# An attention head loop: the sample rows' projection stands behind the third projection tile instead of behind the values product

## The chip, the cores and the metric

The kernel runs on one core of one Trainium2 chip. The metric is the device time of one execution in microseconds (us); the time of a kernel is the median of its runs. A core has TensorE (PE in the profile, its weight loads PEld), VectorE (DVE), ScalarE (ACT), GpSimd (POOL) and SyncE (SP), which issues most of the DMA transfers. Each engine works through its own queue in program order and waits on semaphores for the others.

## The reference, cut to what matters

Two layers are computed for a prompt of 512 rows and for 8 sample rows of one token each. The change touches only the first layer, attention over 8 heads of width 128, and there only the input projection and what is done with it:

```python
def attention_layer(x, q_pos0, k_past, v_past, norm_g, w_in, q_g, k_g, w_out):
    h = rmsnorm(x, norm_g)
    q, k, v, g = jnp.split(h @ w_in, 4, axis=-1)          # (1024, 4 * 8 * 128)
    pos = q_pos0 + jnp.arange(T)
    q = rope(rmsnorm(q.reshape(B, T, A_HEADS, A_HEAD_DIM), q_g), pos)
    k = rope(rmsnorm(k.reshape(B, T, A_HEADS, A_HEAD_DIM), k_g), pos)
    o = moba_attention(q, k_all, v_all, q_pos0).reshape(B, T, A_WIDTH)
    return x + (o * jax.nn.silu(g)) @ w_out, k, v
```

The prompt's attention of a head (scores, softmax, values) follows its projection. The sample rows attend to a paged cache, in a later stage of the kernel.

## The kernel before, in words

The kernel is a series of stages, separated by a barrier of all engines. The first large one, `build_attention`, works head by head; the change is in it. All orders are written out by hand, engine by engine, and semaphore counts tie them together.

For each head the weights of q, k, v and gate (1024 x 512) are loaded by SP into `w` (in the trace `w_in`), in two buffers. ACT casts them in four pieces to `w_hi` (line 325), POOL subtracts in four pieces to get the rest `w_lo` (line 450), and PE projects the four prompt tiles of 128 rows with three reduced-precision products per slice of 128: high by high, low by high, high by low (`project`, line 625, 24 matmuls a tile into `pj`). The 8 sample rows are projected in full fp32 directly from `w`: `samples`, line 613, 8 matmuls into four quadrants of one PSUM bank `pj_s`, shown as 16 records. ACT copies this bank out (line 341) and DVE adds the quadrants (lines 495 to 497).

The loop is a software pipeline. In `step(h)` PE projects head h+1 (`n(0)` to `n(3)`, one call for each tile), while it transposes the probabilities of head h-1 (line 642), multiplies them with the values (`values`, line 657, into `o_ps`), projects the sample rows of head h+2, transposes q, k and gate of head h (`turn_group(h, j, 0)` to `2`, line 637), and computes head h's scores (line 649). The sample projection stands in the steps of heads 0 to 5: for heads 6 and 7 there is no head h+2. The values product and the transposed probabilities are absent in step 0.

The order of ACT in a step, without its first copies, is: casts 0 and 1 of head h+2's weights, `take_proj` of tiles 0 and 1 (line 335, `raw`), `take_tr` of q, k, gate (lines 355 and 358), cast 2, `take_proj` of tile 2, the two first exponentials, `take_smp` (line 341), cast 3, `take_proj` of tile 3, the last exponentials. In it the first `take_proj` of a step waits for the values product:

```python
                if t == 0:
                    need(act, o_ready, h - 1)
```

Two transposed groups share two PSUM banks in turn, so that group 2 (the gate) waits until ACT has taken group 0 (q):

```python
                need(pe, tr_taken, 7 * h + g - 1)
```

POOL's subtraction of piece i waits for the cast and for the sample projection of that piece, which reads `w` too:

```python
                    pool.wait_ge(w_cast, 4 * h + i + 1)
                    pool.wait_ge(smp_proj, 4 * h + i + 1)
```

DVE's order in a step is: norm and rotation of head h (`norm_rope`, lines 525 to 539), the gate product (line 543, `sg`, for which the transposes of line 637 wait), the gated output of head h-1 (line 564), then for tiles 0 and 1 the mask, maximum and its scaling (lines 550 to 552), the reciprocal and the scaling of the probabilities (lines 557 and 558), the sum of the sample rows' quadrants, and the same softmax part for tiles 2 and 3.

Of the kernel before, what the change touches and what calls it, by code (L numbers as in the profile page):

```python
# [44 lines left out]
def need(eng, sem, value):  # L45

    if isinstance(value, int) and value <= 0:
        return
    eng.wait_ge(sem, value)
# [149 lines left out]
def build_attention(nc, c, io):  # L199

    with ExitStack() as ctx:
# [389 lines left out]
        def _(pe):  # L591
# [15 lines left out]
            def samples(h, j, turn):  # L607

                need(pe, smp_summed, h)
                for i in range(4):  # L610
                    pe.wait_ge(w_in[j][i], 32 * (turn + 1))
                    for k in (2 * i, 2 * i + 1):
                        last = nc.tensor.matmul(pjs[QUADS[k % 4], :], h_s[:, k, :],
                                                w[:, j, k, :, :].rearrange("p m d -> p (m d)"),
                                                start=(k < 4), stop=(k >= KT - 4))
                    last.then_inc(smp_proj, 1)

            def project(h, j, t):
                need(pe, raw_ready, NT * h + t - 1)
                for k in range(KT):  # L620
                    if t == 0 and k % 2 == 0:
                        pe.wait_ge(w_split, 4 * h + k // 2 + 1)
                    hi, lo = (a[:, k, t * P:(t + 1) * P] for a in (h_hi, h_lo))
                    for n, (a, b) in enumerate(((hi, w_hi), (lo, w_hi), (hi, w_lo))):
                        last = nc.tensor.matmul(pj[:, t % 2, :], a, b[:, j, k, :, :].rearrange("p m d -> p (m d)"),  # L625
                                                start=(k == 0 and n == 0), stop=(k == KT - 1 and n == 2))
                last.then_inc(proj, 1)

            def turn_group(h, j, g):
                need(pe, tr_taken, 7 * h + g - 1)  # L630
                bank = tr[:, (7 * j + g) % 2, :]
                if g < 3:
                    if g == 0:
                        pe.wait_ge(sg_ready, h + 1)
                    for t in range(NT):
                        src = sg[:, j, t, :] if g == 2 else qk[:, j, t, g, :]
                        last = nc.tensor.transpose(bank[:, t * P:(t + 1) * P], src, c.ident[:])
                else:
                    t = g - 3
                    pe.wait_ge(p_normed, NT * h + t + 1)  # L640
                    for k in range(t + 1):
                        last = nc.tensor.transpose(bank[:, k * P:(k + 1) * P], prob[:, t, k * P:(k + 1) * P], c.ident[:])
                last.then_inc(tr_ready, 1)

            def scores(h, t):
                if t == 0:
                    pe.wait_ge(tr_taken, 7 * h + 2)
                need(pe, p_exp, NT * h + t - 1)
                nc.tensor.matmul(sc[:, t % 2, 0:(t + 1) * P], qT[:, t * P:(t + 1) * P], kT[:, 0:(t + 1) * P],
                                 start=True, stop=True).then_inc(s_ready, 1)  # L650

            def values(h, j):


                pe.wait_ge(tr_taken, 7 * h + 7)
                for k in range(NT):
                    last = nc.tensor.matmul(ops[:, k * P:], raw[:, j, k, 2, :], probT[:, k, k * P:],
                                            start=(k == 0), stop=(k == NT - 1))
                last.then_inc(o_ready, 1)

            def step(h, j, with_next=True, next_turn=None):
                n = (lambda t: project(h + 1, 1 - j, t)) if with_next else (lambda t: None)
                later = not (isinstance(h, int) and h == 0)
                n(0)
                if later:
                    for g in range(3, 7):
                        turn_group(h - 1, 1 - j, g)
                n(1)
                if later:
                    values(h - 1, 1 - j)  # L670
                if next_turn is not None:
                    samples(h + 2, j, next_turn)
                for g in range(3):
                    turn_group(h, j, g)
                n(2)
                scores(h, 0)
                scores(h, 1)
                n(3)
                scores(h, 2)
                scores(h, 3)  # L680
# [5 lines left out]
            for t in range(NT):  # L686
# [6 lines left out]
                pe.wait_ge(h_done, 2 * (t + 1))  # L693
                project(0, 0, t)
            step(0, 0, next_turn=1)
            with pe.Fori(0, A_HEADS // 2 - 2) as i:
                step(2 * i + 1, 1, next_turn=i + 1)
                step(2 * i + 2, 0, next_turn=i + 2)
# [1636 lines left out]
```

## Time and profile before

| What | Value |
| --- | --- |
| time, median of 3 runs | 1200.29 us (1198.73 to 1202.17) |
| the profiled execution: its own time, its span | 1195.23 us, 1193.5 us |
| PE busy over the span | 1090.0 us, 91% |
| DVE, ACT, POOL busy over the span | 49%, 29%, 14% |
| granted TensorE clock, mean over the span | 0.961 of full speed |

The span is the time from the first to the last recorded instruction. Busy shares are means over all stages; the change acts in the first quarter of the span alone (the head steps lie between about 58 and 300 us), so what counts is what PE waits for there. Timeline rows give the start and the length of an instruction or of a run of equal ones, in us from the start of the span; on PE consecutive instructions overlap, so distances between starts tell more than lengths.

### The profile page before, as it was taken

The numbers are of one execution on the slowest core, as the hardware profiler recorded it, in microseconds if no ns is written. First come the engines' busy times: TensorE is split into PE (matmuls) and PEld (weight loads), VectorE is DVE, ScalarE is ACT, GpSimd is POOL, SyncE is SP. The second block draws the span as 40 slices with busy tenths as digits, with TensorE's granted clock in tenths as the row PEclk, the third lists the DMA queues.
The fourth block names the chain that finished last, engine by engine and source line by source line (L and its number), as shares of the span: only waits on it lengthen the run. The fifth ranks groups of instructions, "written<-read, shape, count | busy, mean of one in ns | idle before, by whom it ended". The sixth has DMA issues, their size and how long they took to land. (4 is left out here: it accounts for less than half of the span.)

```text
span 1193.5 us, 14731 instructions
## 1 busy us (share of the span) xinstructions
PE 1090.0 (91%) x4981; PEld 712.8 (60%) x4981; DVE 585.5 (49%) x996; ACT 341.6 (29%) x641; POOL 172.6 (14%) x148
## 2 busy tenths in 40 slices
PE   5899999996896599999599999999999999996998
PEld 3677777773343287777464477446844585443776
DVE  4655555556476345454333643463444544456332
ACT  4433444423000011111244314431333223422310
POOL 5433444311000000000210102010110101010000
PEclk9999999997898699999799999999999999997999
DMA  8232222322875444444338952698249931984211
GB/s 239 71 90 79 69 67 70 89 89 89 305 250 204 165 78 144 143 142 180 75 116 302 358 142 91 221 338 226 90 134 333 306 82 40 317 322 151 71 71 72
DMA packets 140524, 191.57 MB, mean 161 GB/s; under 512 B 28482, under 2 KB 81586, under 8 KB 138902
## 3 DMA queue, kind: packets, MB, share of 16 engines
q1 hardware_dynamic: 112790, 156.25, 40.3%
q0 software_dynamic: 5808, 24.35, 6.3%
q10 hardware_dynamic: 21872, 10.28, 3.1%
q8 instruction: 31, 0.51, 0.2%
q14 instruction: 23, 0.19, 0.0%
HBM read 135.73 MB, written 55.24 MB: 160 GB/s over the span
## 5 line engine op out<-in xcount | busy, mean ns | idle before, releaser
L1800 DVE SCALAR_TENSOR_TENSOR state<-state,s_all,outer 128x1024 f32<-128x1024 f32 x64 | 81.3, 1283 | 104.0 <-DMA state<-in_state_C 76.0
L1989 PE MATMUL tok_ps<-w_og,hT 128*128 128x512 f32 (+1 forms) x320 | 121.5, 598 | 0.0
L1312 PE MATMUL xm_ps<-hT,shared 128*128 128x260 f32 x512 | 118.3, 390 | 1.5 <-PEq L111 1.2
L625 PE MATMUL pj<-w_hi_a,h_hi_a 128*128 128x512 f32 x256 | 106.5, 416 | 5.8 <-POOL w_lo_a L450 5.8
L1312 PEld LDWEIGHTS xm_ps<-hT,shared 128*128 128x128 f32 x512 | 97.5, 193 | 22.3 <-issue 5.5
L1660 ACT ACTIVATE outer<-v_bcast,k_cols 128x512 f32<-128x512 f32 x128 | 81.8, 710 | 86.7 <-DMA v_bcast<-keep_v_rows 86.7
L625 PE MATMUL pj<-w_lo_a,h_hi_a 128*128 128x512 f32 x256 | 101.2, 395 | 0.0
L625 PE MATMUL pj<-w_hi_a,h_lo 128*128 128x512 f32 x256 | 100.8, 394 | 0.0
L450 POOL TENSOR_TENSOR w_lo_a<-w_in,w_hi_a 128x1024 fp32r<-128x1024 f32 x32 | 77.9, 2458 | 88.8 <-ACT w_hi_a L325 49.6
L1989 PEld LDWEIGHTS tok_ps<-w_og,hT 128*128 128x128 f32 (+1 forms) x320 | 48.7, 169 | 70.1 <-issue 63.8
L1923 PE MATMUL col_ps<-hT,shared 128*128 128x260 f32 x384 | 86.7, 384 | 0.0
L1923 PEld LDWEIGHTS col_ps<-hT,shared 128*128 128x128 f32 x384 | 72.0, 190 | 13.2 <-issue 2.6
L927 PE MATMUL out_ps<-w_in,oT 128*128 128x512 f32 (+1 forms) x160 | 64.8, 684 | 6.1 <-DVE x L854 3.8
L625 PEld LDWEIGHTS pj<-w_hi_a,h_hi_a 128*128 128x128 f32 x256 | 48.1, 188 | 20.3 <-POOL w_lo_a L450 8.0
L2019 PE MATMUL tok_ps<-v_m,shared 128*128 128x512 f32 x128 | 59.0, 604 | 0.8 <-DVE og L1824 0.8
L625 PEld LDWEIGHTS pj<-w_hi_a,h_lo 128*128 128x128 f32 x256 | 48.2, 188 | 11.7 <-issue 1.4
L625 PEld LDWEIGHTS pj<-w_lo_a,h_hi_a 128*128 128x128 f32 x256 | 48.0, 188 | 11.3
L2221 PE MATMUL y_ps<-w_hi,g_hi 128*128 128x512 f32 x128 | 50.4, 394 | 2.2 <-DVE g_lo L2178 1.8
L927 PEld LDWEIGHTS out_ps<-w_in,oT 128*128 128x128 f32 (+1 forms) x160 | 26.4, 184 | 43.1 <-issue 38.0
L2221 PE MATMUL y_ps<-w_hi,g_lo 128*128 128x512 f32 x128 | 49.9, 390 | 0.0
L2221 PE MATMUL y_ps<-w_lo,g_hi 128*128 128x512 f32 x128 | 49.8, 389 | 0.0
L335 ACT ACTIVATE raw<-pj,x_r 128x512 f32<-128x512 f32 x32 | 21.3, 686 | 96.3 <-PE pj L625 66.0
(273 smaller groups left out, 1607.5 us busy)
## 6 DMA issues: line engine op xcount, KB each, us to landing
state<-in_state_C SPq DMA_DIRECT2D x64, 512.0 KB, 5.6
out_C_sample<-state SPq DMA_DIRECT2D x64, 512.0 KB, 6.2
w_in<-in_a_w_in SPq DMA_DIRECT2D x64, 256.0 KB, 4.0
shared<-in_m_w_in SPq DMA_DIRECT2D x10, 1024.0 KB, 6.2
kv_cache<-in_cache_k SPq DMA_DIRECT2D x16, 512.0 KB, 4.7
kv_cache<-in_cache_v SPq DMA_DIRECT2D x16, 512.0 KB, 5.4
w_og<-in_m_w_in POOLq DMA_DIRECT2D x4, 2048.0 KB, 11.8
v_bcast<-keep_v_rows SPq DMA_DIRECT2D x32, 256.0 KB, 5.9
```

The costliest lines, as they stand in the source:

```text
L335: nc.scalar.activation(raw[:, j, t, :, :].rearrange("p m d -> p (m d)"), pj[:, t % 2, :], ACT.Copy, scale=x_r[:, t:t + 1]).then_inc(raw_re ...
L450: nc.gpsimd.tensor_tensor(w_lo[:, j, k], w[:, j, k], w_hi[:, j, k].bitcast(F32), ALU.subtract).then_inc(w_split, 1)
L625: last = nc.tensor.matmul(pj[:, t % 2, :], a, b[:, j, k, :, :].rearrange("p m d -> p (m d)"), start=(k == 0 and n == 0), stop=(k == KT - 1 ...
L927: last = nc.tensor.matmul(out_ps[out, g % 2, :], c.oT[:, h, t * P:t * P + p], wo[:, h, n * 512:(n + 1) * 512], start=(h < sums), stop=(h > ...
L1312: last = nc.tensor.matmul(xm_ps[:, 2 * (f % 2) + s, 0:HALF], w[:, f // 2, k, (f % 2) * P:(f % 2 + 1) * P], c.hT[:, k, s * HALF:(s + 1) * H ...
L1660: last = nc.scalar.activation(outer[:, g, d, :], vb[:, b % 2, :], ACT.Copy, scale=kc[:, 2 * g + d, b:b + 1])
L1800: nc.vector.scalar_tensor_tensor(out=state[:, k % 4], in0=state[:, k % 4], scalar=s_all[:, 0, ds(h, 1), b], in1=outer[:, g], op0=ALU.mult, ...
L1923: last = nc.tensor.matmul(col_ps[:, u % 4, 0:HALF], wz[:, f % 2, k, :], c.hT[:, k, s * HALF:(s + 1) * HALF], start=(k == 0), stop=(k == KT ...
L1989: last = nc.tensor.matmul(tok_ps[out, u % 2, :], c.hT[:, k, t * P:t * P + p], wg[:, k, :], start=(k < sums), stop=(k >= KT - sums))
L2019: last = nc.tensor.matmul(tok_ps[:, u % 2, :], kd[:, s, d * P:(d + 1) * P], v[:, s, :], start=(s == 0), stop=(s == NT - 1))
L2221: last = nc.tensor.matmul(ps[:, bank(n, t), :], a, b, start=(first_f and f == 0 and k == 0), stop=(last_f and f == HALF_F - 1 and k == 2))
```

## The change

In `step`, the call of the sample rows' projection moves from behind the values product to behind the third tile of the next head's projection, ahead of the first scores. Nothing else changes: the same instructions with the same waits, on every engine; only PE's order differs.

```diff
                 n(1)
                 if later:
                     values(h - 1, 1 - j)
-                if next_turn is not None:
-                    samples(h + 2, j, next_turn)
                 for g in range(3):
                     turn_group(h, j, g)
                 n(2)
+                if next_turn is not None:
+                    samples(h + 2, j, next_turn)
                 scores(h, 0)
                 scores(h, 1)
                 n(3)
```

On PE, in the step of head 5, this is the piece between the values product (`o_ps`) and the transposes of q (`norm_ps_a<-ident,qk`); a minus marks what stood there before:

```order
 L657 MATMUL o_ps<-shared,raw 128x256
 L657 MATMUL o_ps<-shared,raw 128x128
-L613 MATMUL pj_s<-w_in,h_s 8x512 [waits w_in1_0,smp_summed]
-L613 MATMUL pj_s<-w_in,h_s 8x512
-L613 MATMUL pj_s<-w_in,h_s 8x512 [waits w_in1_1]
-L613 MATMUL pj_s<-w_in,h_s 8x512
...
-L613 MATMUL pj_s<-w_in,h_s 8x512 [waits w_in1_3]
 L637 MATMUL norm_ps_a<-ident,qk 128x128 [waits sg_ready,tr_taken]
 L637 MATMUL norm_ps_a<-ident,qk 128x128 x3
```

The eight matmuls of the sample rows are gone from this place, with their waits for the four weight pieces, and the first transpose, which waits for `sg_ready` and `tr_taken`, follows the values product directly.

On PE again, the same step, between the last matmuls of the third projection tile (`pj`) and the first scores (`sc`); a plus marks what is new:

```order
 L625 MATMUL pj<-w_hi_a,h_lo 128x512
 L625 MATMUL pj<-w_lo_a,h_hi_a 128x512
+L613 MATMUL pj_s<-w_in,h_s 8x512 [waits w_in1_0,smp_summed]
+L613 MATMUL pj_s<-w_in,h_s 8x512
+L613 MATMUL pj_s<-w_in,h_s 8x512 [waits w_in1_1]
+L613 MATMUL pj_s<-w_in,h_s 8x512
...
+L613 MATMUL pj_s<-w_in,h_s 8x512 [waits w_in1_3]
 L649 MATMUL sc<-kT,qT 128x128 [waits p_exp,tr_taken]
 L649 MATMUL sc<-kT,qT 128x256 [waits p_exp]
```

The eight matmuls stand here now, with the same waits, and the two scores that were directly behind the projection tile come after them.

## Rows read from the trace of the kernel before

**Rows 1.** One head step: length, busy of PE, PEld, DVE, ACT, POOL, granted clock, DMA.

```profile
183.90:216.00 32.10, 31.72 (x154) 23.67 (x153) 18.62 (x34) 13.56 (x27) 13.06 (x6) 1.00 0.31 84
```

**Rows 2.** Timeline of PE, one head step: start, length, instruction, [idle before <-releaser].

```profile
189.56 2.32 PE L657 MATMUL o_ps<-shared,raw 128*128 128x512 f32 x8
191.81 1.90 PE L613 MATMUL pj_s<-w_in,h_s 128*8 128x512 f32 x16
193.65 1.09 PE L637 MATMUL norm_ps_a<-ident,qk 128*128 128x128 f32 x8
194.98 0.66 PE L637 MATMUL norm_ps_a<-ident,sg 128*128 128x128 f32 x4 [0.24 <-ACT qT L355]
...
201.03 0.82 PE L649 MATMUL sc<-kT,qT 128*128 128x128 f32 x4
...
208.34 0.79 PE L625 MATMUL pj<-w_hi_a,h_hi_a 128*128 128x512 f32 x1
...
214.31 1.61 PE L642 MATMUL norm_ps_a<-ident,shared 128*128 128x128 f32 x10
...
223.58 1.90 PE L613 MATMUL pj_s<-w_in,h_s 128*8 128x512 f32 x16
```

**Rows 3.** Timeline of PE, the step for head 6, which has no sample projection.

```profile
253.16 2.32 PE L657 MATMUL o_ps<-shared,raw 128*128 128x512 f32 x8
...
257.31 0.66 PE L637 MATMUL norm_ps_a<-ident,sg 128*128 128x128 f32 x4 [0.96 <-ACT qT L355]
```

**Rows 4.** Timeline of ACT in the same two steps.

```profile
192.00 1.26 ACT L335 ACTIVATE raw<-pj,x_r 128x512 f32<-128x512 f32 x2 [4.74 <-PE o_ps L657]
194.34 0.58 ACT L355 COPY qT<-norm_ps_a 128x512 f32<-128x512 f32 x1 [1.08 <-PE norm_ps_a L637]
...
255.52 1.26 ACT L335 ACTIVATE raw<-pj,x_r 128x512 f32<-128x512 f32 x2 [6.49 <-PE o_ps L657]
256.67 0.58 ACT L355 COPY qT<-norm_ps_a 128x512 f32<-128x512 f32 x1
```

**Rows 5.** Timeline of PE, then ACT, in the first step (head 0).

```profile
63.33 0.40 PE L625 MATMUL pj<-w_hi_a,h_lo 128*128 128x512 f32 x1
63.56 0.40 PE L625 MATMUL pj<-w_lo_a,h_hi_a 128*128 128x512 f32 x1
63.89 1.90 PE L613 MATMUL pj_s<-w_in,h_s 128*8 128x512 f32 x16
...
64.00 0.69 ACT L335 ACTIVATE raw<-pj,x_r 128x512 f32<-128x512 f32 x1 [4.93 <-PE pj L625]
```

**Rows 6.** Timeline of POOL in the step of rows 2.

```profile
193.00 7.08 POOL L450 TENSOR_TENSOR w_lo_a<-w_in,w_hi_a 128x1024 fp32r<-128x1024 f32 x3 [6.46 <-PE pj_s L613]
205.25 2.40 POOL L450 TENSOR_TENSOR w_lo_a<-w_in,w_hi_a 128x1024 fp32r<-128x1024 f32 x1 [5.17 <-ACT w_hi_a L325]
```

**Rows 7.** Timeline of DVE in the step of rows 2.

```profile
202.11 0.15 DVE L552 TENSOR_SCALAR nmax<-nmax 128x1 f32<-128x1 f32 x1
...
203.26 0.29 DVE L558 TENSOR_SCALAR shared<-shared,rinv 128x128 f32<-128x128 f32 x1
...
203.99 0.35 DVE L558 TENSOR_SCALAR shared<-shared,rinv 128x256 f32<-128x256 f32 x1
...
208.09 0.30 DVE L550 TENSOR_TENSOR sc<-sc,causal 128x128 f32<-128x128 f32 x1 [1.60 <-PE sc L649]
...
211.37 0.49 DVE L558 TENSOR_SCALAR shared<-shared,rinv 128x512 f32<-128x512 f32 x1
...
221.14 0.82 DVE L543 SCALAR_TENSOR_TENSOR sg<-th,raw 128x640 f32<-128x640 f32 x1
```

**Rows 8.** Timeline of POOL, then DVE, where both worked from SBUF.

```profile
52.96 3.67 POOL L450 TENSOR_TENSOR w_lo_a<-w_in,w_hi_a 128x1024 fp32r<-128x1024 f32 x1
...
54.34 2.98 DVE L531 TENSOR_TENSOR rot<-raw,sin_g 128x640 f32<-128x640 f32 x1
```

**Rows 9.** Line 528 by source: durations ns min/median/max, first and last start.

```profile
L528 DVE TENSOR_SCALAR qk_ss<-qk_ss x8: 171/173/700, 52.3 to 277.1; 128x10 f32<-128x10 f32 x8
```

## The prediction

> **What bounds the kernel now.** I read the busy time of one head step first, then PE's timeline in it, then those of the engines that PE waits for. A step is 32.10 us long and PE is busy for 31.72 of them, at the full granted clock of 1.00, which is the 2.4 GHz level [rows 1]. So in this stage PE sets the pace: a change pays or costs what it does to PE's own queue. Less than 0.4 us of a step is idle. The page's list of groups shows the same stage only as a mean; the timeline shows where the idle time is. The step has one repeated wait between the values product and the second projection tile after it: the gate's transposes (line 637, `sg`) wait 0.24 us for ACT's copy of q, `qT` [rows 2]. The sample projection stands just ahead of these transposes, from 191.81 to 193.65, 1.84 us, and the reader should see what it covers: ACT begins the two `raw` copies only when the values product has ended (192.00) and could not take q before they are done, 1.15 us later [rows 4].
>
> **What the change does on PE.** It removes nothing and adds no instruction; the eight matmuls, their waits, and no DMA, move past twelve transposes and one projection tile. Two places count.
>
> At the old place the cover goes. The trace holds this case already: the step for head 6 has no sample projection. From the start of the values product to the start of the gate's transposes it takes 257.31 - 253.16 = 4.15 us, with an idle 0.96 us for `qT` [rows 3]; with the sample projection it takes 194.98 - 189.56 = 5.42 us [rows 2]. ACT shows why: the `raw` copies start at 255.52 and `qT` right behind them at 256.67, without any idle time, where before the change in the other step ACT had 1.08 us to spare [rows 4]. So taking away 1.84 us of PE work shortens this stretch by only 5.42 - 4.15 = 1.27 us.
>
> At the new place the work costs all of its length. Behind a projection tile the first sample matmul starts 0.33 us after the start of the last projection matmul [rows 5]; the projection matmuls before it are 0.23 us apart, so 0.10 us are lost there, and then 1.84 us. Sum for a step: 1.84 + 0.10 - 1.27 = 0.67 us lost. There are five such steps (heads 1 to 5): 3.35 us. The bounds are 0.57 (no 0.10 us at the entry) and 0.8 us (a slower exit into the scores, whose weight load is then in the open), 2.9 to 4 us together.
>
> Step 0 has no values product, and `raw` is copied at 64.00, when the transposes may begin (63.8); the distance from the start of the transposes to that of the gate's stays the same, since the samples move from 63.89 to the new place whole [rows 5]. Only the 0.1 us at the entry is left: sum 3.45 us.
>
> **What is late next: POOL.** The subtractions wait for the sample projection. Before, POOL starts the first at 193.00, 1.19 us behind the first sample matmul, three take 7.08 us, and the fourth waits for its cast until 205.25 [rows 6]. I now count in the times of rows 2 with the scores at 201.03 kept in place: the samples stand from 199.19, POOL starts at 200.38, and four in a row at 2.36 us end near 209.8. The next head's first tile starts at 208.34 and wants the pieces one by one, each six matmuls (1.4 us) after the other: the third at 211.2, the fourth at 212.6 [rows 2]. They are ready at about 207.5 and 209.8. That wait stays hidden with more than 2 us to spare.
>
> **What is late next: DVE.** Before, three of four subtractions ran where DVE had no SBUF work; now they all run beside the softmax of tiles 0 and 1. Where both read SBUF, one holds up the other: a scaling of 10 elements (line 528) took 0.70 us once instead of 0.173 and ended when a subtraction ended and the next began, at 53.0 [rows 8, 9]; the rotation of line 531 takes 2.98 us, though line 543 of the same size takes 0.82 [rows 7, 8]; one subtraction takes 3.67 us instead of 2.4 [rows 6, 8]. In each case one instruction waited out the other. Applied to the new place: the scaling of the probabilities (line 558) at 203.26 meets the second subtraction, which ends at 205.1, and the next (ready at 205.5) meets the third, which ends near 207.5. Then the sample sum, 2.1 us as before (from the end of line 558 at 204.34 to the idle time at 206.49), ends at 209.8, and the mask of tile 2 starts there instead of at 208.09, where it had 1.60 us of idle time ahead of it [rows 7]. DVE is 1.7 us late. Who waits for it? The transposes of the probabilities start at 214.31 [rows 2]; the last scaling of tile 3 ended at 211.9 and now ends at 213.6 [rows 7]. Covered. The gate product `sg` ended at 221.96 and now ends at 223.7 [rows 7], while the values product ends at 223.58 [rows 2], and the transposes could now start there. They start 0.15 to 0.2 us late, but the gate's transposes wait anyway for `qT`, which ACT can't take before 1.34 us behind the values product (192.00 - 191.81, and 1.15) [rows 2, 4], and ACT's copy needs the first transposes to start only 0.69 us ahead of it (194.34 - 193.65) [rows 2, 4]. So 0.65 us of lateness are free. Value taken: nothing. If the cover fails, see the second rival.
>
> **The sum.** +3.45 us, against the profiled execution's span of 1193.5 us and its own time of 1195.23. Nothing later absorbs it, since PE's heads are followed by a barrier. On the median of the runs: 1200.29 + 3.4 = 1203.7 us, 0.28% slower. The profiled execution is 5 us below that median, so the difference is what I forecast, more than the level.
>
> **Rivals.**
> First, *the cover was not needed*. If ACT took q before its `raw` copies, or these were quick enough, the samples would only be shifted, and the 0.24 us wait could even go. Six steps with 0.24 us give a gain of 1.4 us: 1198.9. More can't be had: all idle time of a step is 0.38 us [rows 1], 2.3 us in six steps. The trace of head 6's step speaks against it. A plain zero (1200.3) is a milder form. Chance 0.12 together.
>
> Second, *DVE and POOL collide more than I counted*. The point that decides is the small scaling of line 552, 128 x 1, at 202.11, and once more behind the mask of tile 1 [rows 7]: if it waits for subtractions too, the first costs 0.6 us, the second meets the second subtraction, the probabilities' scalings meet the third and the fourth, and DVE is free at 209.9 instead of 207.7. The sample sum ends at 212.1, the mask of tile 2 is 4.0 us late, `sg` ends at 226.0. The transposes of q then start 2.4 us behind the values product, the gate's 1.33 us after them (194.98 - 193.65) at 3.75 us, where `qT` alone would have let them start at 1.34 + 0.64 = 1.98 (194.98 - 194.34 for the last step): 1.8 us more in each of six steps, 10.8 us in all, 1214.5 us. For it: a 10-element scaling did wait [rows 9]. Against it: the 128 x 1 form has never met a subtraction in this trace. Between the two ends lies any further lateness over the free 0.45 us. Chance 0.17, with all milder forms above 1206.
> The Trainium skill, page "VectorE: DVE Perf Modes", section "Mode 2×_2P", says that a one-source operation takes the second port only when the outermost dimension longer than one is even; 128 x 1 has no such dimension, so by that rule line 552 never waits and the time is 1203.7, not 1214.5. No row of this trace tests it. The page "SBUF — State Buffer", section "Who interferes with whom", calls the shared ports an exclusive lock, held for a whole instruction; the 2.98 us of line 531 agree [rows 8], and it is the rule that speaks against this change.
>
> Third, *POOL becomes late for PE*. Its fourth subtraction would have to slip by 2.8 us; with the collisions above it ends at 209.9 to 210, so only a late cast could do it (cast 3 follows the first exponentials, 1 us). Price, 1 us in six steps: 1210. Chance 0.04.
>
> **How the numbers follow.** Main case 0.67, rivals 0.12, 0.17, 0.04. About 0.3% (3.6 us) is what a measurement of this kernel can tell from no change, and my 3.4 us stand just below it; the spread of 3.4 us between the three runs before blurs it further. The main case therefore splits into 0.36 within and 0.31 slower. The first rival gives 0.09 within and 0.03 faster, the others 0.02 within and 0.19 slower. Sum: faster 0.03, same 0.47, slower 0.50. The range goes from 1200.5, where most of the first rival is left out, to 1209.5, which holds the milder half of the second; about 2 in 10 are outside.
>
> **What would show it.** In the profile of the changed kernel, in the steps of heads 1 to 5: the gate's transposes wait about 0.95 us for `qT` instead of 0.24, and ACT takes q right behind its `raw` copies; the step is 0.67 us longer; the samples stand behind the last matmul of the third tile with a gap near 0.1 us. POOL's four subtractions form one block beside DVE's softmax; line 558 for tiles 0 and 1 shows 1.8 to 2.2 us instead of 0.29 and 0.35, line 552 still 0.15; the idle time ahead of the mask of tile 2 is gone, and no PE wait names `w_lo` in these steps. I am wrong if line 552 is stretched, if the transposes of q (`norm_ps_a<-ident,qk`) wait for `sg` by more than 0.6 us, if the transposes of the probabilities wait for DVE, or if PE's step length doesn't change.

## The result, and the profile after

The changed kernel took 1203.21 us (median of 14 runs, 1200.28 to 1209.18), the kernel before in the same comparison 1200.57 us. One slow run of the kernel before (1420.51 us) is left out of the ratio; without it that kernel's median is 1200.29 us, 2.9 us below the changed kernel's. The ratio is 1.0038, with a 95% interval of 1.0024 to 1.0052: slower by 2.9 to 6.2 us, so the distance of the medians lies at the lower end of the interval. Measured once more (e8) it was 1.0032 (1.0011 to 1.0053). The profiled execution took 1200.28 us, its span is 1198.6 us, 5.1 us more than before.

The busy time of one head step, from the values product of one step (192.00) to that of the next, with the columns of [rows 1]:

```profile
192.00:224.60 32.60, 31.62 (x151) 23.35 (x150) 21.67 (x34) 13.17 (x25) 12.61 (x5) 1.00 0.30 81
```

PE's timeline in this step, the counterpart of [rows 2]:

```profile
192.00 2.32 PE L657 MATMUL o_ps<-shared,raw 128*128 128x512 f32 x8
194.63 1.06 PE L637 MATMUL norm_ps_a<-ident,qk 128*128 128x128 f32 x8 [0.30 <-DVE sg L543]
196.24 0.66 PE L637 MATMUL norm_ps_a<-ident,sg 128*128 128x128 f32 x4 [0.54 <-ACT qT L355]
...
202.38 1.90 PE L613 MATMUL pj_s<-w_in,h_s 128*8 128x512 f32 x16
204.22 0.92 PE L649 MATMUL sc<-kT,qT 128*128 128x128 f32 x4
...
217.60 1.61 PE L642 MATMUL norm_ps_a<-ident,shared 128*128 128x128 f32 x10
...
224.61 2.32 PE L657 MATMUL o_ps<-shared,raw 128*128 128x512 f32 x8
```

A step from values product to values product is 224.61 - 192.00 = 32.61 us here, against 31.76 us before (221.32 - 189.56). The transposes of the gate start 4.24 us behind the values product (5.42 before), and their wait for `qT` is 0.54 us. In front of it a new wait shows, 0.30 us for `sg`. The sample projection starts at 202.38 and the scores 1.84 us later.

ACT in this step, the counterpart of [rows 4]; the copy of q begins right behind the `raw` copies, with no idle time ahead of it:

```profile
194.44 1.27 ACT L335 ACTIVATE raw<-pj,x_r 128x512 f32<-128x512 f32 x2 [4.74 <-PE o_ps L657]
195.59 0.59 ACT L355 COPY qT<-norm_ps_a 128x512 f32<-128x512 f32 x1
```

POOL, the counterpart of [rows 6]: one block of four subtractions, which starts 11.57 us behind the values product, where the first three started 3.44 us behind it before.

```profile
203.57 9.48 POOL L450 TENSOR_TENSOR w_lo_a<-w_in,w_hi_a 128x1024 fp32r<-128x1024 f32 x4 [12.96 <-PE pj_s L613]
```

DVE, the counterpart of [rows 7]:

```profile
205.40 0.15 DVE L552 TENSOR_SCALAR nmax<-nmax 128x1 f32<-128x1 f32 x1
...
206.55 1.84 DVE L558 TENSOR_SCALAR shared<-shared,rinv 128x128 f32<-128x128 f32 x1
...
208.50 2.32 DVE L558 TENSOR_SCALAR shared<-shared,rinv 128x256 f32<-128x256 f32 x1
...
213.01 0.30 DVE L550 TENSOR_TENSOR sc<-sc,causal 128x128 f32<-128x128 f32 x1
...
226.06 0.82 DVE L543 SCALAR_TENSOR_TENSOR sg<-th,raw 128x640 f32<-128x640 f32 x1
```

The reader is to see three things. Line 552 (205.40) takes its usual 0.15 us though a subtraction is under way (203.57 to 213.05). Line 558 takes 1.84 and 2.32 us instead of 0.29 and 0.35. And the mask of tile 2 (213.01) has lost the 1.60 us of idle time ahead of it.

Over five steps, from the values product of head 1's step to that of head 6's step, the changed kernel needs 257.19 - 93.68 = 163.51 us, the kernel before 253.16 - 93.61 = 159.55 us: 32.70 and 31.91 us a step, 3.96 us in all. Step 0 costs next to nothing: its scores start at 73.15 before and at 73.16 after, and the first values product at 93.61 and 93.68, 0.07 us later. Of the other 1.1 us between the two spans 0.7 fall behind the last place that the change touches, between the last scores in head 6's step (269.57 before, 273.70 after) and the first matmul of the next stage (302.00 and 306.82): 32.43 us before, 33.12 us after. The instructions are the same. What differs is TensorE's clock in places of it. The last two scores of head 7 take 2.19 us before and 3.36 us after; busy times and granted clock around them, before:

```profile
288.70:290.90 2.20, 2.05 (x6) 0.91 (x7) 1.82 (x8) 0.56 (x2) 0.00 (x0) 1.00 0.00 0
```

and after:

```profile
293.10:296.50 3.40, 3.36 (x6) 1.57 (x6) 2.33 (x9) 1.13 (x4) 0.00 (x0) 0.50 0.00 0
```

They run at the full clock before and at half of it, the 1.2 GHz level, after. I don't count this to the change, and the experiments' profiles bear that out. The same stretch takes 32.43 us in e8, the changed kernel once more, and 32.44 us in e5; it takes 33.13 us in e4 and 32.94 us in e1, where the sample projection never moved to the new place. The remaining 0.3 us of the spans I have not traced.

### The profile page after: what moved, and what is told of

It reads as the page before. It is cut to its first block and busy times, and to the rows that moved or that the text cites. A ratio compares the mean times of both kernels' runs of the same rounds, so it can differ in the third digit from the quotient of the medians.

```text
span 1198.6 us, 14731 instructions
## 1 busy us (share of the span) xinstructions
PE 1091.8 (91%) x4981; PEld 714.2 (60%) x4981; DVE 606.8 (51%) x996; ACT 341.4 (28%) x641; POOL 172.9 (14%) x148
```

## The experiments

The table gives each run's step length as above (the distance between the two values products, divided by five), the distance from the values product to the gate's transposes in the step of head 4, and the ratio to the kernel before with its interval. Step lengths come from one profiled execution each.

| Kernel | step us | values to gate us | ratio |
| --- | --- | --- | --- |
| before | 31.91 | 5.42 | 1 |
| after | 32.70 | 4.24 | 1.0038 (1.0024 to 1.0052) |
| e1, samples within the transposes | 31.38 | 4.95 | 0.9972 (0.9955 to 0.9989) |
| e2, samples behind the gate's transposes | 32.72 | 4.23 | 1.0036 (1.0018 to 1.0054) |
| e3, after, q copied first | 32.37 | 3.92 | 1.0013 (0.9999 to 1.0027) |
| e4, before, q copied first | 32.15 | 5.41 | 1.0007 (0.9989 to 1.0025) |
| e5, before, 1.5 us more on DVE | 31.90 | 5.42 | 0.9994 (0.9973 to 1.0015) |
| e6, after, 1.5 us more on DVE | 33.60 | 5.35 | 1.0079 (1.0049 to 1.0108) |
| e7, samples behind the first scores | 32.74 | 4.23 | 1.0029 (1.0005 to 1.0054) |
| e8, after once more | 32.72 | 4.23 | 1.0032 (1.0011 to 1.0053) |
| e9, e2 with 1.5 us more on DVE | 32.74 | 4.23 | 1.0034 (1.0015 to 1.0053) |
| e10, e2 with q copied first | 31.96 | 3.43 | 1.0005 (0.9986 to 1.0025) |
| e11, e1 once more | 31.38 | 4.95 | 0.9985 (0.9969 to 1.0001) |

The intervals are as wide as the effect is large, so the readings below go by the step lengths; these repeat to 0.02 us (after and e8, e1 and e11).

My theory: the change costs PE the cover of a wait for ACT, and nothing else of weight. Rivals: the collisions of DVE and POOL cost part of it; or the sample matmuls cost their entry and exit wherever they leave the old place.

**e1: the samples between the transposes of k and of the gate.**

```diff
-                if next_turn is not None:
-                    samples(h + 2, j, next_turn)
-                for g in range(3):
-                    turn_group(h, j, g)
+                turn_group(h, j, 0)
+                turn_group(h, j, 1)
+                if next_turn is not None:
+                    samples(h + 2, j, next_turn)
+                turn_group(h, j, 2)
                 n(2)
```

> The sample projection stands between the transposes of k and those of the gate, so it fills the time in which the gate's transposes wait for ACT's copy of q. My theory (the changed kernel lost the cover of that wait, 0.8 us a step): the distance from the start of the values product to the start of the gate's transposes is about 5.2 us (before 5.42 to 5.49), no wait for qT is left, and the kernel is as fast as before or up to 1.2 us faster (ratio to before 0.999 to 1.000). Rival (it is the entry and exit of the sample matmuls that cost, wherever they leave their old place): about 0.2 us a step slower than before, 1 us in all.

PE's timeline in the step of head 4, then ACT's:

```profile
189.19 2.32 PE L657 MATMUL o_ps<-shared,raw 128*128 128x512 f32 x8
191.34 1.04 PE L637 MATMUL norm_ps_a<-ident,qk 128*128 128x128 f32 x8
192.31 1.90 PE L613 MATMUL pj_s<-w_in,h_s 128*8 128x512 f32 x16
194.14 0.66 PE L637 MATMUL norm_ps_a<-ident,sg 128*128 128x128 f32 x4
...
200.19 0.82 PE L649 MATMUL sc<-kT,qT 128*128 128x128 f32 x4
```

```profile
191.62 1.26 ACT L335 ACTIVATE raw<-pj,x_r 128x512 f32<-128x512 f32 x2 [4.74 <-PE o_ps L657]
192.78 0.58 ACT L355 COPY qT<-norm_ps_a 128x512 f32<-128x512 f32 x1
```

ACT starts the copy of q at 192.78, while PE is in the sample matmuls, and the gate's transposes follow these at 194.14 with no wait at all. The rival falls. My theory holds in its direction and was too modest in size: the distance is 4.95 us, not 5.2, so 0.53 us a step are gained, not 0.2. Besides the 0.24 to 0.32 us wait, about 0.10 us went at the entry (the values product is followed by transposes after 2.15 us, by sample matmuls after 2.25), and 0.12 us because the eight transposes of q and k are followed by sample matmuls after 0.97 us, by the gate's transposes in the kernel before only after 1.09 us, the wait not counted (194.98 - 193.65, less 0.24).

**e2: the samples directly behind the gate's transposes.** It takes the cover away as the change does, but leaves POOL's subtractions early. The edit is shown against the kernel before.

```diff
-                if next_turn is not None:
-                    samples(h + 2, j, next_turn)
                 for g in range(3):
                     turn_group(h, j, g)
+                if next_turn is not None:
+                    samples(h + 2, j, next_turn)
                 n(2)
```

> The sample projection stands directly behind the gate's transposes, ahead of the third projection tile. The cover of the wait for qT is gone as in the changed kernel, but POOL starts its subtractions 5.6 us earlier than there, and three of the four are over before DVE's softmax begins. If the lost cover is the cause: 0.75 to 0.85 us a step slower than before, 4 us in all (ratio 1.0033), as the changed kernel. If the collisions of DVE and POOL made part of the loss: the step is shorter than the changed kernel's by that part. Line 558 shows 0.29 and 0.35 us again, and idle time stands ahead of the mask of tile 2.

PE, POOL and DVE in the step of head 4:

```profile
195.82 2.32 PE L657 MATMUL o_ps<-shared,raw 128*128 128x512 f32 x8
197.97 1.04 PE L637 MATMUL norm_ps_a<-ident,qk 128*128 128x128 f32 x8
200.05 0.66 PE L637 MATMUL norm_ps_a<-ident,sg 128*128 128x128 f32 x4 [1.04 <-ACT qT L355]
200.63 1.90 PE L613 MATMUL pj_s<-w_in,h_s 128*8 128x512 f32 x16
...
208.13 0.82 PE L649 MATMUL sc<-kT,qT 128*128 128x128 f32 x4
```

```profile
201.82 7.10 POOL L450 TENSOR_TENSOR w_lo_a<-w_in,w_hi_a 128x1024 fp32r<-128x1024 f32 x3 [9.03 <-PE pj_s L613]
212.34 2.40 POOL L450 TENSOR_TENSOR w_lo_a<-w_in,w_hi_a 128x1024 fp32r<-128x1024 f32 x1 [3.42 <-ACT w_hi_a L325]
```

```profile
210.37 0.29 DVE L558 TENSOR_SCALAR shared<-shared,rinv 128x128 f32<-128x128 f32 x1
...
211.09 0.35 DVE L558 TENSOR_SCALAR shared<-shared,rinv 128x256 f32<-128x256 f32 x1
...
215.19 0.30 DVE L550 TENSOR_TENSOR sc<-sc,causal 128x128 f32<-128x128 f32 x1 [1.59 <-PE sc L649]
```

Three subtractions are over at 208.92, before line 558 of DVE's softmax starts (210.37); it is back at 0.29 and 0.35 us, and 1.59 us of idle time stand ahead of the mask of tile 2. The collisions are gone, and the step is 32.72 us, as in the changed kernel (32.70). DVE's lateness reaches PE in front of the transposes of q (the wait for `sg`), and the distance from the values product to the gate's transposes, which would take up its cost, is the same in both: 4.24 us here and 4.25 us in the changed kernel, as means over the five steps. So the collisions cost the changed kernel nothing. The wait for `qT` is 1.04 us where the samples used to cover it.

**e3 and e4: ACT copies q ahead of the two `raw` copies,** in the changed kernel (e3) and in the one before (e4).

```diff
+                take_tr(h, j, 0)
                 n(0)
                 n(1)
-                for g in range(3):
+                for g in (1, 2):
                     take_tr(h, j, g)
                 cast(2)
```

> The changed kernel with another order on ACT: the copy of q comes ahead of the two raw copies. If ACT's order is what makes the gate's transposes wait, their wait falls from 0.54 to 1.11 us to about 0.24, but the third projection tile then waits some 0.15 us for the first raw copy: a gain of 0.5 us a step over the changed kernel, 2.5 us in all, so 1.5 us slower than before (ratio 1.001). If the wait has another cause, the time stays that of the changed kernel (1.0035).

> The kernel before with q copied ahead of the raw copies. The sample projection covers the raw copies here, so nothing is to be had: the wait of 0.24 us stays, and the third projection tile waits about 0.15 us for the first raw copy in each of six steps: 0 to 1 us slower than before (ratio 1.000 to 1.001). If ACT's order mattered by itself, this kernel would gain what the changed one gains from it.

e3, PE in the step of head 4, then ACT:

```profile
193.75 2.32 PE L658 MATMUL o_ps<-shared,raw 128*128 128x512 f32 x8
196.37 1.06 PE L638 MATMUL norm_ps_a<-ident,qk 128*128 128x128 f32 x8 [0.30 <-DVE sg L544]
197.67 0.66 PE L638 MATMUL norm_ps_a<-ident,sg 128*128 128x128 f32 x4 [0.24 <-ACT qT L355]
...
204.02 1.90 PE L614 MATMUL pj_s<-w_in,h_s 128*8 128x512 f32 x16
```

```profile
197.03 0.59 ACT L355 COPY qT<-norm_ps_a 128x512 f32<-128x512 f32 x1 [5.59 <-PE norm_ps_a L638]
197.52 1.27 ACT L335 ACTIVATE raw<-pj,x_r 128x512 f32<-128x512 f32 x2
```

The same edit gains 0.33 us a step in the changed kernel and loses 0.24 us in the one before. So the wait comes from ACT's order, and only without the cover. The loss in e4 lies where I expected it, in the third projection tile, which now waits for the first `raw` copy, but it is larger: from the gate's transposes to the scores it takes 6.30 us instead of 6.05 to 6.10, about 0.22 us and not 0.15. The gain in e3 was less than the 0.5 us that I expected, in part for the same reason, in part because DVE's lateness for `sg` (0.30 us at 196.37) is no longer hidden once the wait for `qT` is down to 0.24 us. The second part was a guess until e10 tested it.

**e5, e6: one more reduction on DVE,** 1.49 us, whose result nothing uses, in the steps of heads 0 to 5.

```diff
                     if t == 0 and with_sum:
                         smp_sum(h + 2, j)
+                        chain(nc.vector.tensor_reduce(idle, rot[:, 0], AX_X, ALU.add))
```

(cut: the tile `idle` that it writes and the loop's count of DVE instructions)

> The kernel before with one extra VectorE reduction of 128 x 1280 elements (1.49 us, its result is used by nothing) behind the sample rows' sum, in the steps of heads 0 to 5. DVE has 1.60 us of idle time ahead of the mask of tile 2, so this is absorbed: the step stays at 31.8 to 32.0 us, time as before (ratio 0.999 to 1.001). If DVE's chain were a bound already, 1.5 us in each of six steps, 9 us slower.

> The changed kernel with the same extra VectorE reduction of 1.49 us. My theory: the collisions with POOL have used up DVE's idle time, and what is left is the time that the transposes of q may be late before the gate's transposes notice, 0.3 to 0.5 us. So 1.0 to 1.2 us of it show in each of six steps: 6 to 7 us more than the changed kernel, 10 to 11 us slower than before (ratio 1.009), with PE waiting for sg. If DVE still had room, no more than the changed kernel (1.0035).

e5, DVE in the step of head 4 (the reduction, then the mask of tile 2; line numbers are one higher than before):

```profile
207.77 1.47 DVE L579 TENSOR_REDUCE idle<-rot 128x10 f32<-128x1280 f32 x1
209.48 0.30 DVE L551 TENSOR_TENSOR sc<-sc,causal 128x128 f32<-128x128 f32 x1 [0.24 <-PE sc L651]
```

e6, PE in the same step, from the values product on (line numbers are two higher):

```profile
195.87 2.32 PE L659 MATMUL o_ps<-shared,raw 128*128 128x512 f32 x8
199.92 1.07 PE L639 MATMUL norm_ps_a<-ident,qk 128*128 128x128 f32 x8 [1.73 <-DVE sg L544]
201.22 0.66 PE L639 MATMUL norm_ps_a<-ident,sg 128*128 128x128 f32 x4 [0.24 <-ACT qT L356]
```

In the kernel before the reduction takes the place of the idle time (1.60 us fall to 0.24) and the step stays at 31.90 us. In the changed kernel the same reduction costs 33.60 - 32.70 = 0.90 us a step, and PE waits up to 1.73 us for `sg`. Of 1.5 us, 0.6 were absorbed: somewhat more than the 0.3 to 0.5 us that I gave, and the ratio stays at 1.0079 instead of 1.009. DVE is all but a bound in the changed kernel, without having cost it anything.

**e9: the same reduction on e2's placement.** It tells whether the collisions, and not the new place as such, took DVE's idle time.

> The sample projection directly behind the gate's transposes (as in the second experiment), with the extra reduction of 1.49 us on DVE. There POOL's subtractions met no SBUF work of DVE and 1.6 us of idle time stood ahead of the mask of tile 2. If the collisions are what took DVE's idle time in the changed kernel, the reduction is absorbed here: step 32.5 to 32.9 us as in the second experiment, ratio to before 1.0036. If the idle time had gone with the lost cover, or with the place of the transposes alone, the step is 0.8 to 1 us longer, as in the changed kernel with the reduction (33.3 to 33.8 us), ratio 1.008.

PE in the step of head 4:

```profile
193.59 2.32 PE L659 MATMUL o_ps<-shared,raw 128*128 128x512 f32 x8
195.74 1.04 PE L639 MATMUL norm_ps_a<-ident,qk 128*128 128x128 f32 x8
197.82 0.66 PE L639 MATMUL norm_ps_a<-ident,sg 128*128 128x128 f32 x4 [1.04 <-ACT qT L356]
```

No wait for `sg`, the step is 32.74 us as in e2: the reduction is absorbed in full. The collisions took the room.

**e10: e2's placement with q copied first.**

> The sample projection directly behind the gate's transposes, and q copied ahead of the raw copies. In the changed kernel q first gained 0.37 us a step, not 0.5, and I put the rest down to DVE being late for the transposes of q. Here DVE is not late: the gate's transposes start 3.43 to 3.5 us after the values product in every step, and the samples behind them cover the wait of the third projection tile for the first raw copy. So 0.8 us a step less than the second experiment: 31.9 to 32.1 us a step, as before (ratio 0.999 to 1.001). If the rest had another cause, the gain is 0.4 us a step (ratio 1.002).

PE in the step of head 4:

```profile
191.09 2.32 PE L658 MATMUL o_ps<-shared,raw 128*128 128x512 f32 x8
193.25 1.04 PE L638 MATMUL norm_ps_a<-ident,qk 128*128 128x128 f32 x8
194.52 0.66 PE L638 MATMUL norm_ps_a<-ident,sg 128*128 128x128 f32 x4 [0.24 <-ACT qT L355]
195.11 1.90 PE L614 MATMUL pj_s<-w_in,h_s 128*8 128x512 f32 x16
```

0.76 us a step less than e2, 31.96 us, as before the change (31.91). With no collisions there is no lateness of DVE: the gate's transposes start after 3.43 us in place of 3.92 in this step, after 3.46 in place of 3.69 us in the mean of five, which is the 0.2 us of e3 that I had guessed. The other 0.2 us between e3 and e10 are the third projection tile's wait for the first `raw` copy, which the samples now cover.

**e7: the samples behind the first scores.** POOL and DVE collide as in the changed kernel, but DVE has a head start.

```diff
                 n(2)
-                if next_turn is not None:
-                    samples(h + 2, j, next_turn)
                 scores(h, 0)
                 scores(h, 1)
+                if next_turn is not None:
+                    samples(h + 2, j, next_turn)
                 n(3)
```

(against the changed kernel)

> The sample projection stands behind the first two scores instead of ahead of them. The cover of the wait for qT is lost as in the changed kernel, POOL and DVE collide again, but DVE's softmax starts 1.8 us earlier against POOL, so that its mask of tile 2 is not late. If only the lost cover costs: 0.8 us a step, 4 us slower than before (ratio 1.0033), as the changed kernel. If DVE's lateness cost something there, this kernel is faster than the changed one by that.

DVE in the step of head 4, line 558 twice and the mask of tile 2:

```profile
204.66 2.18 DVE L558 TENSOR_SCALAR shared<-shared,rinv 128x128 f32<-128x128 f32 x1
...
206.95 2.32 DVE L558 TENSOR_SCALAR shared<-shared,rinv 128x256 f32<-128x256 f32 x1
...
211.52 0.30 DVE L550 TENSOR_TENSOR sc<-sc,causal 128x128 f32<-128x128 f32 x1
```

The collisions are there (2.18 and 2.32 us), and the step is 32.74 us. A third placement with another state of DVE, and the same loss.

**e8 and e11: repeats** of the changed kernel and of e1.

> The changed kernel once more, beside the others on the same chip: step 0.75 to 0.85 us longer than before in the steps of heads 1 to 5, 4 us slower, ratio 1.0035; the excess of its first profiled execution over that (5.1 us) was TensorE's clock in the last head's step and does not come again as such.

> The fastest version once more: the sample projection between the transposes of k and of the gate, 31.3 to 31.4 us a step in place of 31.8 to 32.0, in six steps 3 us, ratio 0.997 to 0.998.

e8 has 32.72 us a step and the ratio 1.0032. e11 has 31.38 us a step and the ratio 0.9985, whose interval (0.9969 to 1.0001) just reaches no change; with the 0.9972 of e1 the best version is faster than the kernel before by about 0.2%. From the traces, 0.53 us in five steps and 0.56 us in step 0 make 3.2 us, a ratio of 0.9973.

POOL's wait for the sample projection was left in place in every run: `w_lo` is written over `w`, so the subtraction must not overtake the matmuls that read `w`.

## Why the prediction was right

**The cover at the old place.** Right, by the row of head 6's step. I had 1.27 us of shortening; it is 1.18 to 1.19 us in four steps and 1.26 in one (5.42 - 4.24 in the step shown). Head 6's step has its distance at 4.15 us, the other steps at 4.16 to 4.30. I took the shortened distance of one step from another's, and the two differ: ACT's `raw` copies start 2.36 us behind the start of the values product in head 6's step (255.52 - 253.16), but 2.44 us in head 4's (192.00 - 189.56) [rows 2, 3, 4] and up to 2.51 us in the others. That shifts `qT` and the gate's transposes with it, and is the 0.08 us. Why the copies start at these distances is open.

**The entry and the exit at the new place.** In the step shown, the distance from the gate's transposes to the samples is 6.14 us where 6.05 us led to the scores: 0.09 us, as predicted (0.10). The exit was a bound that I left out of the value taken: from the first scores to the next values product it is 20.39 us (224.61 - 204.22) instead of 20.29 (221.32 - 201.03), and the first scores' record is 0.92 us long instead of 0.82. The means over the five steps add up to the measured loss: the samples' own length 1.83 us, the entry 0.08, the exit 0.08, less a shortening of 1.20 us, make 0.79 us a step. The forecast was 1.84 + 0.10 - 1.27 = 0.67. The 0.79 us lie at the upper end of my bounds of 0.57 to 0.8, and five steps lose 3.96 us instead of 3.35. So the mechanism was right, and two terms were mis-sized: the shortening, 0.07 us too large, and the exit, 0.08 us that I put at nothing. With the measured terms and the 0.07 us of step 0 the sum gives 4.0 us, or 1204.3 us; the ratio's middle, 1.0038, is 4.6 us, and its interval of 2.9 to 6.2 us holds both, and the forecast of 3.45 us as well.

**Step 0.** Predicted 0.1 us, measured 0.07: 0.01 up to the scores and 0.06 behind them.

**POOL.** As predicted: the block of four ends at 213.05 (203.57 + 9.48); the next head's first tile starts at 211.63 and wants its last piece 4.2 us later. No wait of PE for `w_lo` is in these steps.

**DVE.** The collisions came where I put them, with 1.84 and 2.32 us. The gate product ends at 226.88, the values product 2.16 us after 224.61, at 226.77, so the transposes of q could start at 226.9; in the five steps they start 0 to 0.5 us late, where I had 0.15 to 0.2, but within the 0.65 us that I called free. The wait for `qT` takes up what they leave: 0.54 us where they are latest, 1.11 us where they are on time. e2 and e7 show that this is indeed free, e6 that little is left, and e9 that it is the collisions that used it up.

**The rivals.** The first (the cover isn't needed) is out by e1, e2 and e3. The second turned on line 552: it stays at 0.15 us in all 32 places, and in 12 of them, two in each of the steps 0 to 5, a subtraction is under way. The Trainium skill, page "VectorE: DVE Perf Modes", section "Mode 2×_2P", says that an operation with one source, all in SBUF, uses the second port when its outermost dimension longer than one is even, or odd and equal for source and destination; the prediction left out the odd case, which changes nothing for a form that has no such dimension. The trace agrees, in that the 128 x 128 and 128 x 256 scalings wait and the 128 x 1 form does not. The third did not come.

**The chances.** I split evenly between no measurable change and slower, since my sum stood just below what can be told. With the two terms at their measured size the traces give 4.0 us, 0.34%, just above it.

## What to carry to other kernels

On the engine that sets the pace, work placed between a request to another engine and the use of its answer costs less than its length. Before moving it, look for a step of the same loop in which it is absent: its distances give the price. Then look for the smallest gap that it can fill, here between the transposes that ACT was already busy behind and the group that waits for ACT; that was worth 0.5 us a step without any new instruction. And an idle stretch that another engine loses (here DVE's 1.6 us) is a cost only for the next change, but it is one.

## What the runs showed that I had not expected

A VectorE instruction that a subtraction held up was let through at its end, though POOL's next subtraction was ready to start: line 558 starts at 206.55 and ends at 208.4, the next one starts at 208.50, meets the next subtraction and ends at 210.8. So a row of four held DVE up by one subtraction for each instruction, and took 9.48 us itself, hardly more than at the pace of three before (7.08 us, so 9.44 for four). The transitions between full matmuls and the sample rows' small ones cost PE about 0.1 us on the way in behind a projection tile or a values product, and 0.08 us on the way out into the scores. Behind transposes it depends on which: behind those of k (e1) no loss can be told, behind those of the gate the samples start after 0.58 us (200.63 - 200.05 in e2), where the projection tile started after 0.41 us (195.39 - 194.98 in the kernel before). Why the two differ is open.
